# Wide squares for the head norms, and the stick-breaking scores ahead of the latent-attention scores

### Which function is being tuned?

```python
def rms_norm(x, g):
    return x * lax.rsqrt(jnp.mean(x * x, axis=-1, keepdims=True) + 1e-6) * g

h = rms_norm(x, attn_norm_g[layer])
cols = h @ w_in[layer]                 # 416 columns for A, 768 for B, 768 for C
# A, latent attention ("mla"): 4 heads of 96
q = (rms_norm(cols[..., :256], cq_norm_g) @ w_uq).reshape(B, S, 4, 96)
kv = (rms_norm(cols[..., 256:384], ckv_norm_g) @ w_ukv).reshape(B, S, 4, 128)
k = concat(kv[..., :64], k_pe of every head)
q, k = rms_norm(q, qn_g), rms_norm(k, kn_g)      # norms over the 96 of one head
q, k = rope on the last 32 of each head
o_a = causal_softmax(q, k, v)
# B, local heads ("swa"): 8 query heads, 2 key heads of 64, window 128
q, k = rms_norm(q, swa_qn_g), rms_norm(k, swa_kn_g)   # norms over the 64 of one head
o_b = windowed_softmax_with_sinks(q, k, v)
# C, stick-breaking ("stick"): 4 heads of 64, no norms
z = q @ k.T * 64 ** -0.5
a = exp(log_sigmoid(z) + reverse cumulative sum of log_sigmoid(-z)), strictly causal
o_c = a @ v
x = x + concat(norm(o_a), norm(o_b), norm(o_c)) @ w_out[layer]
x = x + SwiGLU(rms_norm(x, ffn_norm_g[layer]))
```

### What was edited?

In both layers, the squares of the latent heads become one ScalarE operation per token tile (768 elements wide), and those of the local heads one per tile (640 wide); VectorE sums them by head with a `tensor_reduce`. VectorE does weight piece 15 ahead of the rotation, and takes out column chunk 3 ahead of the norms of the local heads. On TensorE the transposes of the stick-breaking columns and the scores `z` come ahead of the transposes of the local heads, one `stay_warm` call becomes shorter and one is dropped; the transposed local queries go to banks 1 and 2 and not 4 and 5, so that two of the latent scores wait until these are read. ScalarE copies the transposed local keys after the first stick-breaking head, and VectorE copies the stick keys between the two tiles of the local norms.

```diff
--- before.py
+++ after.py
@@ -586,22 +586,6 @@
                     ins.then_inc(pe_done, pe_p.step(("mla_T", l, j)))
 
                 for a in range(TT):
-                    pe.wait_ge(*cols_in_sbuf(l, 2, a))
-                pe.wait_ge(const_loaded, 16)
-                stay_warm(4, 2)
-                pe.wait_ge(dve_done, at(("swa_n", l)))
-                for i in range(4):
-                    for a in range(TT):
-                        ins = pe.transpose(ps[:, 4 + i // 2, (i % 2) * T + a * P:(i % 2) * T + (a + 1) * P],
-                                           swa_q[:, a, i * P:(i + 1) * P], ident)
-                    if i % 2:
-                        ins.then_inc(pe_done, pe_p.step(("swa_q_T", l, i // 2)))
-                pe.wait_ge(act_done, at(("mlaT", l, 0)))
-                for a in range(TT):
-                    ins = pe.transpose(ps[:, 0, a * P:(a + 1) * P], cols[:, a, C_BK:C_BV], ident)
-                ins.then_inc(pe_done, pe_p.step(("swa_k_T", l)))
-
-                for a in range(TT):
                     pe.wait_ge(*cols_in_sbuf(l, 3, a))
                 for i, c0 in ((0, C_CQ), (1, C_CK)):
                     for j in range(2):
@@ -610,11 +594,9 @@
                                                cols[:, a, c0 + j * P:c0 + (j + 1) * P], ident)
                     ins.then_inc(pe_done, pe_p.step(("stick_T", l, i)))
 
-
+                pe.wait_ge(const_loaded, 16)
+                stay_warm(4, 1)
                 pe.wait_ge(act_done, at(("stickT", l, 0)))
-                pe.wait_ge(dve_done, at(("stickT", l, 1)))
-                pe.wait_ge(act_done, at(("mlaT", l, 1)))
-                stay_warm(1, 1)
                 pe.wait_ge(dve_done, at(("stickT", l, 1)))
                 for h in range(HC):
                     o, j = HD * (h % 2), h // 2
@@ -625,6 +607,18 @@
                                     start=False, stop=False, skip_group_check=True)
                     ins.then_inc(pe_done, pe_p.step(("z", l, h)))
 
+                pe.wait_ge(dve_done, at(("swa_n", l)))
+                pe.wait_ge(act_done, at(("mlaT", l, HA - 1)))
+                for a in range(TT):
+                    ins = pe.transpose(ps[:, 0, a * P:(a + 1) * P], cols[:, a, C_BK:C_BV], ident)
+                ins.then_inc(pe_done, pe_p.step(("swa_k_T", l)))
+                for i in range(4):
+                    for a in range(TT):
+                        ins = pe.transpose(ps[:, 1 + i // 2, (i % 2) * T + a * P:(i % 2) * T + (a + 1) * P],
+                                           swa_q[:, a, i * P:(i + 1) * P], ident)
+                    if i % 2:
+                        ins.then_inc(pe_done, pe_p.step(("swa_q_T", l, i // 2)))
+
                 def scores(h, bank, q, k, key):
                     pe.matmul(ps[:, bank, 0:P], q[:, 0:P], k[:, 0:P], start=True, stop=True)
                     ins = pe.matmul(ps[:, bank, P:SEG], q[:, P:T], k[:, 0:T], start=True, stop=True)
@@ -632,6 +626,8 @@
 
                 pe.wait_ge(act_done, at(("swa_kT", l)))
                 for h in range(HA):
+                    if h in (1, 2):
+                        pe.wait_ge(dve_done, at(("swaT", l, h - 1)))
                     scores(h, h, mla_T[0:QK, h, :], mla_T[0:QK, HA + h, :], ("sA", l, h))
 
                 def swa_scores(h):
@@ -1067,10 +1063,9 @@
 
                 for a in range(TT):
                     act.wait_ge(dve_done, at(("kv_in", l, a)))
-                    for h in range(2 * HA):
-                        at_s = 18 + 2 * HA * a + h
-                        nc.scalar.activation(mla_sq[:, QK * (at_s - 18):QK * (at_s - 17)], qk[:, a, h, :], ACT.Square,
-                                             scale=QK ** -0.5, accum_out=stat[:, at_s:at_s + 1]).then_inc(act_done, act_p.step(("mla_sq", l, a)))
+                    nc.scalar.activation(mla_sq[:, 2 * HA * QK * a:2 * HA * QK * (a + 1)],
+                                         qk[:, a, :, :].rearrange("p h d -> p (h d)"), ACT.Square,
+                                         scale=QK ** -0.5).then_inc(act_done, act_p.step(("mla_sq", l, a)))
                 rstd_of(stat[:, 18:34], stat[:, 34:50], ("mla", l))
                 in_lead(l, range(14, 15))
                 cols_out(l, 2)
@@ -1078,11 +1073,10 @@
                 act.wait_ge(act_done, counts.own(act_p))
                 act.wait_ge(dve_done, at(("cols_sb", l, 2, 0)))
                 for a in range(TT):
-                    for h in range(HB + HKV):
-                        at_s = 50 + (HB + HKV) * a + h
-                        nc.scalar.activation(swa_sq[a][:, h * HD:(h + 1) * HD],
-                                             cols[:, a, C_BQ + h * HD:C_BQ + (h + 1) * HD], ACT.Square,
-                                             scale=HD ** -0.5, accum_out=stat[:, at_s:at_s + 1]).then_inc(act_done, act_p.step(("swa_sq", l)))
+                    if a:
+                        act.wait_ge(dve_done, at(("mla_sum", l, 1)))
+                    nc.scalar.activation(swa_sq[a], cols[:, a, C_BQ:C_BV], ACT.Square,
+                                         scale=HD ** -0.5).then_inc(act_done, act_p.step(("swa_sq", l, a)))
                 rstd_of(stat[:, 50:70], stat[:, 70:90], ("swa", l))
                 cols_out(l, 3)
 
@@ -1090,8 +1084,6 @@
                     act.wait_ge(pe_done, at(("mla_T", l, j)))
                     nc.scalar.activation(mla_T[0:QK, 2 * j:2 * j + 2, :].rearrange("p h t -> p (h t)"),
                                          ps[0:QK, j, :], ACT.Copy).then_inc(act_done, act_p.step(("mlaT", l, j)))
-                act.wait_ge(pe_done, at(("swa_k_T", l)))
-                nc.scalar.activation(swa_kT[:], ps[:, 0, 0:T], ACT.Copy, scale=G("swa_k_g", l)).then_inc(act_done, act_p.step(("swa_kT", l)))
                 act.wait_ge(pe_done, at(("stick_T", l, 0)))
                 nc.scalar.activation(stick_qT[:].rearrange("p j t -> p (j t)"), ps[:, 6, :], ACT.Copy,
                                                 scale=HD ** -0.5).then_inc(act_done, act_p.step(("stickT", l, 0)))
@@ -1105,6 +1097,9 @@
                     nc.scalar.activation(stick[:, h, :], stick[:, h, :], ACT.Exp, scale=-1.0).then_inc(act_done, act_p.step())
                     act.wait_ge(act_done, counts.own(act_p))
                     nc.scalar.activation(stick[:, h, :], stick[:, h, :], ACT.Ln, bias=1.0).then_inc(act_done, act_p.step(("ln", l, h)))
+                    if h == 0:
+                        act.wait_ge(pe_done, at(("swa_k_T", l)))
+                        nc.scalar.activation(swa_kT[:], ps[:, 0, 0:T], ACT.Copy, scale=G("swa_k_g", l)).then_inc(act_done, act_p.step(("swa_kT", l)))
 
                 def exps(slot, nm, acc, key):
                     nc.scalar.activation(S[:, slot, 0:P], S[:, slot, 0:P], ACT.Exp, bias=nm[0],
@@ -1370,7 +1365,11 @@
                 dve.wait_ge(dve_done, own())
                 for a in range(TT):
                     dve.wait_ge(act_done, at(("mla_sq", l, a)))
+                    nc.vector.tensor_reduce(stat[:, 18 + 2 * HA * a:18 + 2 * HA * (a + 1)],
+                                            mla_sq[:, 2 * HA * QK * a:2 * HA * QK * (a + 1)].rearrange("p (h d) -> p h d", d=QK),
+                                            AX.X, ALU.add).then_inc(dve_done, dve_p.step(("mla_sum", l, a)))
                     if a == TT - 1:
+                        dve.wait_ge(dve_done, own())
                         nc.vector.tensor_scalar(stat[:, 18:34], stat[:, 18:34], EPS, None, ALU.add).then_inc(dve_done, dve_p.step((("mla", l), "ms")))
                     for i, name in enumerate(("qn_g", "kn_g")):
                         part = qk[:, a, i * HA:(i + 1) * HA, :]
@@ -1378,6 +1377,7 @@
                             "p (o d) -> p o d", o=1).broadcast_to([P, HA, QK]), ALU.mult).then_inc(dve_done, dve_p.step())
                 in_rest(l, range(14, 15))
                 cols_out(l, 2)
+                in_rest(l, range(15, 16))
                 dve.wait_ge(dve_done, own())
                 dve.wait_ge(const_loaded, 16)
                 x1, x2 = qk[:, :, :, NOPE:NOPE + 16], qk[:, :, :, NOPE + 16:QK]
@@ -1388,7 +1388,6 @@
                 dve.wait_ge(dve_done, own())
                 nc.vector.tensor_tensor(x1, rope_t[:, 0], rope_t[:, 1], ALU.subtract).then_inc(dve_done, dve_p.step())
                 nc.vector.tensor_tensor(x2, rope_t[:, 2], rope_t[:, 3], ALU.add).then_inc(dve_done, dve_p.step())
-                in_rest(l, range(15, 16))
                 refine(stat[:, 18:34], stat[:, 34:50], stat_t[:, 0:16], ("mla", l))
                 nc.vector.tensor_tensor(stat[:, 34:50], stat[:, 34:50], C("mla_scale"), ALU.mult).then_inc(dve_done, dve_p.step())
                 dve.wait_ge(dve_done, own())
@@ -1396,8 +1395,13 @@
                 nc.vector.tensor_tensor(qkg, qkg,
                                               stat[:, 34:50].rearrange("p (g o) -> p g o", o=1).broadcast_to(
                                                   [P, 16, QK]), ALU.mult).then_inc(dve_done, dve_p.step(("mla_n", l)))
```

(15 more changed lines are left out.)

### Where does the old version spend its time?

The page is one execution under the profiler, slowest core; times in us unless marked ns, Lnnn a source line. Parts: engine busy times, 40 slices in busy tenths (PEclk is TensorE's granted clock), DMA queues, the critical chain, the costliest instruction groups (busy, mean ns, idle before and its releaser), DMA issues.

```text
span 1326.0 us, 21846 instructions
## 1 busy us (share of the span) xinstructions
PE 1295.8 (98%) x9783; PEld 748.3 (56%) x9783; DVE 339.5 (26%) x670; ACT 322.2 (24%) x702; POOL 0.2 (0%) x4
## 2 busy tenths in 40 slices
PE   7999999999999999999999999999999999999998
PEld 6786999998877744443434444454344444445333
DVE  5666555554676510010010001001011001000100
ACT  5675544444577310010000010001010001000100
POOL 0000000000000000000000000000000000000000
PEclk9999999999999899999999999999999999999999
DMA  9913354356510669999999999999999999999995
GB/s 360 388 57 127 128 190 159 128 197 236 191 64 1 254 255 373 374 359 400 405 409 413 407 409 412 408 409 382 409 409 411 413 405 409 412 408 408 390 407 225
DMA packets 114753, 417.73 MB, mean 315 GB/s; under 512 B 3424, under 2 KB 8160, under 8 KB 102240
## 3 DMA queue, kind: packets, MB, share of 16 engines
q1 hardware_dynamic: 114656, 416.29, 80.6%
HBM read 415.23 MB, written 1.05 MB: 314 GB/s over the span
## 4 chain that ended last, share of the span: by engine, by line
PE 91%; DVE 4%; ACT 3%; DMA 1%; issue 1%; SPq 0%; DVEq 0%; ACTq 0%
PE ps L843 44%; PE ps L858 15%; PE ps L531 7%; PE ps L532 7%; PE ps L533 7%; PE ps L889 2%; PE ps L938 1%; DMA ring<-w_in 1%; PE ps L501 1%; DVE scratch L1425 1%; PE ps L659 1%; ACT scratch L1072 1%; DVE in_lo L1321 1%; PE ps L803 1%; PE ps L787 1%
## 5 line engine op out<-in xcount | busy, mean ns | idle before, releaser
L843 PE MATMUL ps<-ring,xgT 128*64 128x512 f32 (+1 forms) x1536 | 306.0, 550 | 1.3 <-ACT xgT L1208 1.3
L843 PEld LDWEIGHTS ps<-ring,xgT 128*64 128x64 f32 x1536 | 107.5, 137 | 182.9 <-issue 170.9
L1712 DVE TENSOR_TENSOR hT<-ps,hT 128x768 f32<-128x768 f32 (+3 forms) x32 | 24.7, 770 | 576.0 <-PE ps L843 500.3
L843 PE MATMUL ps<-ring,hidT 128*64 128x512 f32 x736 | 167.2, 596 | 0.0
L1533 DVE TENSOR_TENSOR d_lo<-ring,d_hi 128x1024 fp32r<-128x1024 f32 x82 | 100.4, 1225 | 95.4 <-ACT d_hi L1183 95.2
L1224 ACT ACTIVATE hidT<-ps 128x768 f32<-128x768 f32 (+3 forms) x32 | 21.1, 661 | 411.5 <-PE ps L889 206.9
L1183 ACT ACTIVATE d_hi<-ring 128x1024 fp32r<-128x1024 f32 x82 | 87.2, 1063 | 112.9 <-PE ps L533 112.9
L843 PEld LDWEIGHTS ps<-ring,hidT 128*64 128x64 f32 x736 | 50.0, 137 | 94.5 <-issue 93.8
L531 PE MATMUL ps<-hT_hi,d_hi 128*128 128x256 f32 x352 | 99.9, 284 | 0.0
L533 PE MATMUL ps<-hT_hi,d_lo 128*128 128x256 f32 x352 | 99.7, 283 | 0.0
L532 PE MATMUL ps<-hT_lo,d_hi 128*128 128x256 f32 x352 | 99.7, 283 | 0.0
(11 more groups left out here) (260 smaller groups left out, 1398.5 us busy)
## 6 DMA issues: line engine op xcount, KB each, us to landing
ring<-moe_d SPq DMA_DIRECT2D x46, 2048.0 KB, 18.8
ring<-moe_u SPq DMA_DIRECT2D x45, 2048.0 KB, 21.1
ring<-moe_g SPq DMA_DIRECT2D x41, 2048.0 KB, 20.4
more_ring<-moe_g SPq DMA_DIRECT2D x15, 2048.0 KB, 18.4
more_ring<-moe_u SPq DMA_DIRECT2D x11, 2048.0 KB, 18.5
more_ring<-moe_d SPq DMA_DIRECT2D x10, 2048.0 KB, 18.9
ring<-w_in SPq DMA_DIRECT2D x6, 2048.0 KB, 10.1
ring<-dense_g SPq DMA_DIRECT2D x5, 2048.0 KB, 8.0
```

The source lines that it names most:

```text
L843: ins = pe.matmul(ps[q * HALF:(q + 1) * HALF, b0, 0:wide], x, w[:, i * cols + q * wide:i * cols + (q + 1) * wide], start=first, stop=last, ...
L1712: nc.vector.tensor_tensor(hid[:, 0:w], ps_flat[:, 2 * CH:2 * CH + w], sig[:, 0:w], ALU.mult).then_inc(dve_done, dve_p.step((g, s, "hid", c)))
```

### How fast was the old version?

| | |
|---|---|
| time, median of 3 | 1330.05 us |
| the profiled execution | span 1326.0 us |
| PE busy | 1295.8 us (98%), granted clock 0.9 or more in nearly every slice |
| DVE, ACT busy | 339.5 us (26%), 322.2 us (24%) |
| chain that ended last | PE 91%, DVE 4%, ACT 3%, DMA 1%, issue 1% |
| L1072 (squares of the latent heads) on that chain | 1% |

### What happened to the run time?

The edit hardly moved the run time (-0.29%).

The changed kernel took 1325.43 us (median of 20 runs) against 1329.51 us (20 runs): ratio 0.9971, 95% interval 0.9964 to 0.9978, or 3.9 us less by that ratio (2.9 to 4.8); the two medians lie 4.1 us apart. Its profiled execution has a span of 1323.3 us against 1326.0.

What follows compares the result with a forecast made beforehand. The prediction took the mixers as a chain across engines, followed to VectorE's first latent head maximum. Coming 1.5 us sooner in each of two layers, it gave 3.0 us less: 1327.2 us, range 1325.0 to 1330.2.

Steps and rivals of the forecast that it cites:

- The projection ends 1.8 us sooner, and most of it is lost at the latent norm: Projection, each layer: early weight piece 15 ends it about 1.8 us sooner; latent norm ends at 378.6, only 0.2 us sooner.
- VectorE's new sums cost about 0.9 us and 0.75 us each: VectorE: 768-wide sums, about 0.9 us each, between the gain multiplies; two local sums, 0.75 us each, after the latent norm.
- Chunk 3 comes out late, and the stick-breaking scores start 2.9 us sooner: Before the scores: ScalarE takes out chunk 3 at about 381.4 us; z starts at about 384.0 rather than 386.86.
- The local transposes behind the scores cost 1.1 to 1.4 us: After z: local transposes and their copies now follow, costing 1.1 to 1.4 us of the 2.8 gained.
- The first head maximum comes 1.5 us sooner in each layer, and all behind it keeps its length: VectorE's first latent head maximum: at about 387.9 us, some 1.5 us sooner, in both layers; everything after keeps its length.
- With less warming the clock may fall to half in the scores, for a time of 1335 us: TensorE, scores of both layers: granted clock falls to half, kernel about 1335 us; slower by over 0.2% had chance 0.10.
- The total was 2 x 1.5 = 3.0 us: Whole kernel: 1.5 us sooner in each of two layers, with no weights to wait for there, 3.0 us in all.

### Why was the prediction right, and what it did not separate?

The forecast was 1327.2 us, 2.85 us below the 1330.05 us it started from (its own sum, 3.0 us less, gives 1327.05); measured were 1325.43 us, 3.9 us less by the ratio (0.9971, 0.9964 to 0.9978).

**The main cause is the shortened warming; the new orders gain about as much, and the wide squares lose about that much again.** Before, two `stay_warm` calls put 1.72 and 1.10 us of useless multiplications into the chain of waits of each layer, between the latent transposes and the stick-breaking scores. Shortening the one, dropping the other and doing nothing else took the kernel to 0.9974 of its time (0.9963 to 0.9984), which is all of the measured gain within the noise; the whole change with them put back took it to 1.0002 (0.9992 to 1.0012). No other part alone gave a gain clear of noise. Measured in layer 1, from the last up-projection to the first latent head maximum:

| kernel | stretch, us | against before | time ratio |
|---|---|---|---|
| before | 29.07 | | |
| shorter warming alone | 27.55 | -1.52 | 0.9974 |
| orders alone | 27.96 | -1.11 | 0.9991 |
| wide squares alone | 29.76 | +0.69 | 1.0016 |
| the change without shorter warming | 28.67 | -0.40 | 1.0002 |
| the change without wide squares | 26.29 | -2.78 | 0.9968 |
| the change with the old order of transposes | 28.83 | -0.24 | 1.0018 |
| the change | 27.43 | -1.64 | 0.9971 |

Each part has two prices here, alone and inside the whole change. The shorter warming brings 1.5 us alone and 1.2 in the whole (28.67 less 27.43). The orders bring 1.1 alone; in the whole, the new order of the transposes brings 1.4 (28.83 less 27.43), with weight piece 15 early in both. The wide squares take 0.7 away alone and 1.1 in the whole (27.43 less 26.29). The orders and the squares nearly cancel, and what is left is about what the warming gives. But the whole gain needs the new order too: with the old order of the transposes the kernel took 1.0018 (1.0007 to 1.0030) of the time before. Piece 15 and the early chunk 3 were not measured alone.

**The projection ends 1.8 us sooner, and most of it is lost at the latent norm.** Right. From the start of the last up-projection to the end of the last projection matmul it was 19.2 us before and 17.5 after: 1.7 less, for the most part because TensorE no longer waited 1.00 us for weight piece 15 and 0.23 us for piece 14. The latent norm ended 0.35 us sooner; 0.2 was forecast (the end it gave, 378.6 us, is 0.3 sooner than the 378.92 of the trace before).

**VectorE's new sums cost about 0.9 us and 0.75 us each.** Right: 0.95 and 0.87 us on the chain for the 768-wide ones and 1.47 us for the two of 640. The Trainium skill, "VectorE: DVE Perf Modes", section "The perf-mode tier table (the rule you actually need)", gives `tensor_reduce` a single rate for fp32 and bf16, the slowest. The trace agrees as far as it goes, which is fp32: 949 ns for 768 elements is no faster than the two-operand fp32 multiply, of which 1757 ns for 1536 elements give 879 for half.

**Chunk 3 comes out late, and the stick-breaking scores start 2.9 us sooner.** Right. ScalarE had that chunk out 21.0 us after the last up-projection (21.1 by the forecast), and the scores began at 23.5 (23.7 by the forecast), against 26.6 before. But the forecast booked this as the effect of the new order. Of those 3.1 us, 1.3 are warming that no longer ran: with the warming put back into the changed kernel the scores began at 24.8. The forecast spoke of the warming only as a risk for the clock, and never asked what the two calls cost. The sum came out in spite of this because it went by the end of ScalarE's copy of the stick queries, which is what released the scores. The one warming call that is left ended 0.40 us before that release and so cost nothing; the forecast did not look at it, and there it had luck.

**The local transposes behind the scores cost 1.1 to 1.4 us.** Just above: from the first score to the first head maximum it was 2.50 us before and 3.93 after, 1.43 more.

**The first head maximum comes 1.5 us sooner in each layer, and all behind it keeps its length.** Right: 1.67 us in layer 0 and 1.64 in layer 1, then 58.95 us to the router before and 58.99 after. Behind the router's start the two traces differ by 1.0 us the other way, in a place that varies from trace to trace (see the last section).

**With less warming the clock may fall to half in the scores, for a time of 1335 us.** It did not: the granted clock was 1.00, the upper level (2.4 GHz), from 375.6 to 385.6 us, although TensorE was busy for only 4.0 of the first 6.1 us.

**The total was 2 x 1.5 = 3.0 us; 3.9 were measured.** The term that was too small is the one per layer, by 0.15 us each: the scores began 0.2 us sooner than forecast. That makes 3.3 us in the two stretches; the 0.6 us that remain lie inside the interval (2.9 to 4.8), and no run here assigns them.

### What carries over to other kernels?

Look on the chain of waits for work that serves no result: warming is free only while its engine would wait anyway. Here the next inputs were ready 0.9 us into 1.72 us of it, and shortening it alone gave a time (0.9974) as good as the whole change (0.9971) within the noise. The page of the profile before had shown it: among the lines of the chain, `stay_warm` (L501) stood at 1%, as much as the squares of the latent heads (L1072). Before work goes from one engine to another, see which of them carries the chain there: fewer ScalarE instructions (4.37 us down to 1.6) cost time (alone 2.1 us more), because the sums joined VectorE's part of it; without them the changed kernel's stretch is 26.29 us and not 27.43. When a change has several parts, price each alone and also by taking it out of the whole, since the sum can look right with its parts crossed: the old order of transposes, put back into the changed kernel, took the whole gain away.

### What did the runs show that was not expected?

The traces also differ in two places that were not changed. In eight traces, one for each kernel, the time from the router's first transposes in layer 1 to the second group of expert matmuls was 22.6, 23.9, 23.9, 25.0, 25.0, 26.5, 26.5 and 26.6 us with the same instructions, while the rest of the program behind it took 853.7 to 854.3 us in all. What differs there is where the spells at half clock (1.2 GHz) fall. The windows of the granted clock at the first expert's first matmuls, for the changed kernel and then for the same kernel with the warming put back (columns: window; length, busy us of PE, PEld, DVE, ACT, POOL; granted clock; DMA share; GB/s):

```profile
464.00:467.00 3.00, 2.71 (x8) 1.14 (x10) 2.66 (x19) 0.00 (x0) 0.00 (x0) 0.58 0.00 0
467.00:470.00 3.00, 3.00 (x18) 0.94 (x18) 0.89 (x11) 0.00 (x0) 0.00 (x0) 0.85 0.00 0
```

```profile
467.00:470.00 3.00, 2.21 (x12) 0.96 (x14) 2.73 (x16) 0.27 (x2) 0.00 (x0) 1.00 0.00 0
468.00:471.00 3.00, 3.00 (x16) 1.04 (x12) 2.63 (x22) 0.00 (x0) 0.00 (x0) 1.00 0.00 0
```

Sixteen matmuls took 5.35 us in the one and 3.65 in the other. In the kernel before, the spell had come earlier, and TensorE had the upper level back by 464 us (granted clock 1.00 from 464 to 466).

The other place is the start of the program. Layer 0's last up-projection began at 41.23, 41.44, 41.50, 42.89, 42.99, 43.05, 43.11 and 44.20 us, with the same instructions up to there. The first projection matmuls come in groups of three (L531, L532, L533). In the three early traces these groups stand 0.57 us apart; in each of the five late ones, two or three stand 1.04 us apart, and in the latest one more. The kernel before, and then the same with the wide squares:

```profile
12.19 0.35 PE L531 MATMUL ps<-in_hi,in_hT_hi 128*128 128x416 f32 x1
12.76 0.35 PE L531 MATMUL ps<-in_hi,in_hT_hi 128*128 128x416 f32 x1
```

```profile
13.69 0.55 PE L531 MATMUL ps<-in_hi,in_hT_hi 128*128 128x416 f32 x1
14.73 0.55 PE L531 MATMUL ps<-in_hi,in_hT_hi 128*128 128x416 f32 x1
```

So the same matmuls come 0.35 us apart and not 0.19, which is the pace of half clock. The column of the granted clock, though, reads below 1.00 there in only one of the five (0.60 from 12 to 15 us, with the warming put back), so the clock is inferred here from the pace alone.

The Trainium skill, "TensorE: Matmul & The Clock Gate", section "Part 1: The HAM clock gate (the "warmup" mystery)", says that the number of slow matmuls at a kernel's start varies from run to run of one kernel. The eight traces, each of another kernel, fit that at the start and do not prove it. For reading such small changes it means that of a span's difference up to 4 us can be the router's and up to 3 us the start's, and that the stretch in question has to be measured by itself.
